# The down projection's two pairs that open a chunk: seven block products instead of eight

## What was changed

Pairs DOWN and DOWN + 4 leave the list of plain pairs. They use operands 0 to 6 (four blocks and three sums, as the other seven-product pairs do) in place of all four blocks for themselves and the sums for the pairs after them; the fourth block (number 7) is no longer loaded, since no product of seven takes it. Operands 0 to 5 are loaded in the pair in front, each as the place that it takes is freed, and number 6 at the start of the pair. The high parts of 0 to 2 and the low parts of 0 and 1 are made in the pair in front, the others in the pair itself. `add_copy`, which adds ScalarE's copies to the results of the first chunk, now also runs in pair DOWN + 4, where `down_out` did plain additions.

```diff
@@ -50,7 +50,7 @@
 EIGHT = ((0, 0, 0, True), (4, 0, 1, True), (1, 1, 0, False), (5, 1, 1, False), (0, 7, 0, True), (4, 7, 2, True), (1, 6, 0, False),
          (5, 6, 2, False))
 
-PLAIN = (0, 1, PB, PA) + tuple(range(OUT, UP)) + (UP,) + tuple(DOWN + 4 * c for c in range(NCHUNK))
+PLAIN = (0, 1, PB, PA) + tuple(range(OUT, UP)) + (UP,)
 
 
 def plain(p):
@@ -213,7 +213,7 @@
     OP_ORDER.append([(n, q) for n, q in ((0, "a"), (3, "a"), (1, "a"), (0, "b"), (7, "a"), (1, "b"), (7, "b"), (6, "a"), (6, "b"),
                                          (3, "b"), (2, "w"), (5, "w"), (4, "w")) if summed(g) or n in (0, 1, 6, 7)])
 for g in range(5, GENS):
-    OP_ORDER.append([(n, "w") for n in (0, 1, 7, 6, 2, 3, 5, 4)])
+    OP_ORDER.append([(n, "w") for n in range(7)])
 OP_BASE = [sum(len(o) for o in OP_ORDER[:g]) for g in range(GENS + 1)]
 PART = {"w": slice(0, KP), "a": slice(0, KP - 1), "b": slice(KP - 1, KP), **{str(k): slice(k, k + 1) for k in range(KP)}}
 
@@ -804,22 +804,18 @@
             def load_chunk(g, n):
 
                 at, c = op_place(g, n), g - 5
-                sp.wait_ge(s_product, place_freed(FIRST_PAIR[g] if n == 4 else FIRST_PAIR[g] - 1, at))
-                if n in (0, 1, 6, 7):
-                    k, half = {0: (0, 0), 1: (1, 0), 7: (0, 1), 6: (1, 1)}[n]
+                sp.wait_ge(s_product, place_freed(FIRST_PAIR[g] - 1, at))
+                if n in (0, 1, 6):
+                    k, half = {0: (0, 0), 1: (1, 0), 6: (1, 1)}[n]
                     if n == 0:
                         for i in range(2):
                             sp.wait_ge(s_g_out[i], 16 * 4 * (c + 1))
-
-                        sp.wait_ge(s_raw, 32 * (FIRST_PAIR[g] + 1))
                     sp.dma_start(lo_f[at][:], g_spill[KT * c:KT * c + KT].rearrange("(j k) p t -> k p j t", k=2)[k]
-                                 [:, :, half * QT:half * QT + QT]).then_inc({0: s_b11_in, 1: s_r_in[1], 7: s_r_in[0], 6: s_r_in[2]}[n], 16)
+                                 [:, :, half * QT:half * QT + QT]).then_inc({0: s_b11_in, 1: s_r_in[1], 6: s_r_in[2]}[n], 16)
                 else:
                     i = T_PLACES.index(n)
                     if n == 2:
                         sp.wait_ge(s_gt_out, 16 * KP * (c + 1))
-
-                        sp.wait_ge(s_raw, 32 * (FIRST_PAIR[g] + 2))
                     sp.dma_start(lo_f[at][:], t_spill[c, i].rearrange("j p t -> p j t")).then_inc(s_t_in[i], 16)
 
             def load_g(g):
@@ -1053,10 +1049,10 @@
                     store_t(f // 2)
                 for g in range(5, GENS):
 
-                    if p == FIRST_PAIR[g] - 1 and j == 0 and n in (1, 2, 5):
-                        load_chunk(g, {1: 0, 2: 1, 5: 7}[n])
-                    if p == FIRST_PAIR[g] and (n, j) in ((0, 1), (2, 0), (2, 2), (3, 0), (5, 0)):
-                        load_chunk(g, {(0, 1): 6, (2, 0): 2, (2, 2): 3, (3, 0): 5, (5, 0): 4}[n, j])
+                    if p == FIRST_PAIR[g] - 1 and j == 0 and n:
+                        load_chunk(g, n - 1)
+                    if p == FIRST_PAIR[g] and (n, j) == (0, 1):
+                        load_chunk(g, 6)
                 if (p, n, j) == (NPAIR - 2, 3, 0):
 
                     for k in range(2):
@@ -1251,7 +1247,7 @@
             def operand_hi(g, n, part):
                 j, first, at = PART[part], FIRST_PAIR[g], op_place(g, n)
                 if g or n == 2:
-                    act.wait_ge(s_product, place_freed(lead(g) if n == op_place(g, 7) else first - 1, at))
+                    act.wait_ge(s_product, place_freed(lead(g) if n == op_place(g, 7) and g < 5 else first - 1, at))
                 if g == 0:
                     if n < 2:
                         act.wait_ge(s_hf, normed_count(SPLIT, 0, n))
@@ -1515,9 +1511,9 @@
                 todo = ()
                 for g in range(5, GENS):
                     if p == FIRST_PAIR[g] - 1:
-                        todo = {(4, 2): (0,), (5, 2): (1,)}.get((n, j), ())
+                        todo = {(4, 2): (0,), (5, 2): (1,), (6, 3): (2,)}.get((n, j), ())
                     if p == FIRST_PAIR[g]:
-                        todo = {(0, 2): (7,), (1, 2): (6,), (4, 2): (2,), (5, 2): (3,), (6, 2): (5,), (6, 3): (4,)}.get((n, j), ())
+                        todo = {(0, 2): (3,), (1, 1): (4,), (2, 2): (5,), (3, 2): (6,)}.get((n, j), ())
                     for m in todo:
                         operand_hi(g, m, "w")
                     todo = ()
@@ -1617,12 +1613,12 @@
                 for k, n in slots(p):
                     for j in range(4):
                         if (k, j) == (0, 0):
-                            if p and plain(p - 1) and stage(p - 1) != "out" and p <= DOWN + 1:
+                            if p and plain(p - 1) and stage(p - 1) != "out":
                                 quadrant_out(p - 1, Q22)
                             for m in left_over(p):
                                 weight_hi(p, m)
                         if j == 0 and stage(p) != "out":
-                            if plain(p) and p <= DOWN and k in (3, 4, 7):
+                            if plain(p) and k in (3, 4, 7):
                                 quadrant_out(p, {3: Q11, 4: Q21, 7: Q12}[k])
                             if not plain(p) and k in (1, 3, 5):
                                 copied(p, k // 2)
@@ -1862,16 +1858,6 @@
                 out = destination(p, q)
                 dve.tensor_tensor(out, out, MADE[q][0][:], ALU.add).then_inc(s_xadd, 1)
 
-            def down_out(p, q):
-
-                n, region = {Q11: (2, 0), Q21: (3, 1), Q12: (6, 0), Q22: (7, 2)}[q]
-                dve.wait_ge(s_product, product_count(p, n))
-                if q == Q11:
-                    dve.wait_ge(s_comb, 4 * p)
-                dve.wait_ge(s_x1_in[p - DOWN - 4], 16)
-                out = two(destination(p, q))
-                dve.tensor_tensor(out, out, reg[region][:, :, 0:HB], ALU.add).then_inc(s_comb, 1)
-
             def tile_sums(f):
 
                 j = f // 2
@@ -2098,9 +2084,7 @@
                     if p == FIRST_PAIR[g] - 1:
                         lows = {(5, 1): (0,), (6, 2): (1,)}.get((n, j), ())
                     if p == FIRST_PAIR[g]:
-                        lows = {(0, 3): (7,), (1, 3): (6,), (4, 3): (2,), (5, 3): (3,), (6, 3): (5,)}.get((n, j), ())
-                    if p == FIRST_PAIR[g] + 1:
-                        lows = {(0, 3): (4,)}.get((n, j), ())
+                        lows = {(0, 1): (2,), (1, 0): (3,), (2, 1): (4,), (3, 1): (5,), (4, 1): (6,)}.get((n, j), ())
                     for m in lows:
                         operand_lo(g, m, "w")
                 for g in range(5):
@@ -2212,8 +2196,6 @@
                     combine(p, Q12)
                 elif stage(p) == "out":
                     residual_out(p, Q22)
-                elif p == DOWN + 4:
-                    down_out(p, Q22)
 
             def base(p, k, n, j):
                 kind = stage(p)
@@ -2229,8 +2211,6 @@
                 if plain(p):
                     if kind == "out" and j == 0 and k in (3, 4, 7):
                         residual_out(p, {3: Q11, 4: Q21, 7: Q12}[k])
-                    if p == DOWN + 4 and j == 0 and k in (3, 4, 7):
-                        down_out(p, {3: Q11, 4: Q21, 7: Q12}[k])
                     if kind == "pb" and j == 2 and k in (3, 4, 7):
                         gate_b(p, {3: Q11, 4: Q21, 7: Q12}[k])
                 else:
@@ -2242,9 +2222,9 @@
                         if n == 5:
                             add_residual(p, Q22)
                             add_residual(p, Q21)
-                    if p > DOWN + 4 and (n, j) in ((1, 2), (3, 2)):
+                    if p >= DOWN + 4 and (n, j) in ((1, 2), (3, 2)):
                         add_copy(p, Q11 if n == 1 else Q12)
-                    if p > DOWN + 4 and (n, j) == (5, 0):
+                    if p >= DOWN + 4 and (n, j) == (5, 0):
                         add_copy(p, Q22)
                         add_copy(p, Q21)
                     if j == 0 and n in (2, 5, 6):
```

## The program it belongs to

```python
def conv_ffn(h, w_up, w_conv, b_conv, w_down, conv_state):
    up = h @ w_up
    a, val = jnp.split(up, 2, axis=-1)
    ...
    out = (jax.nn.gelu(c) * val) @ w_down
    return out, a_ext[:, -(CONV_W - 1):]
...
    f, conv_new = conv_ffn(rms_norm(x, ln_ffn_g[l]), w_up[l], w_conv[l], b_conv[l], w_down[l], conv_state)
    x = x + f
y = rms_norm(x, ln_final_g)
```

## The kernel as it stood

| | before |
|---|---|
| median of 3 runs, us | 1627.47 (1627.44 to 1630.19) |
| profiled execution, us | 1628.09 |
| its span, us | 1626.3 |
| TensorE (matmuls) busy | 1607.0 us, 99% |
| VectorE busy | 1141.3 us, 70% |
| ScalarE busy | 711.0 us, 44% |
| granted TensorE clock, mean | 0.999 |
| chain that ended last | 92% TensorE, 3% VectorE, 3% DMA |

### One profiled run, no edit

One profiled execution on the slowest core, in us unless ns is written; L12 is line 12 of the kernel. 1 busy time (PEld: TensorE's weight loads), 2 busy tenths in 40 slices (PEclk: granted clock), 3 DMA queues, 4 the chain that ended last, 5 costly groups with the idle time before them and its releaser, 6 DMA issues.

```text
span 1626.3 us, 32456 instructions
## 1 busy us (share of the span) xinstructions
PE 1607.0 (99%) x12909; PEld 1571.6 (97%) x12909; DVE 1141.3 (70%) x2028; ACT 711.0 (44%) x1310; POOL 76.1 (5%) x145
## 2 busy tenths in 40 slices
PE   8999999999999999999999999999999999999997
PEld 8999899999999999999999999999999999999997
DVE  7666565656567869696625888888888776757566
ACT  8434454454444436463434534433343345434312
POOL 2000000000001000001112100000000000100001
PEclk9999999999999999999999999999999999999999
DMA  9354343443437774746742233333323227566312
GB/s 289 123 166 139 101 128 113 118 132 107 142 96 233 220 224 163 250 141 158 174 142 95 60 110 105 108 107 108 100 97 100 80 81 265 135 205 180 105 71 112
DMA packets 272490, 227.05 MB, mean 140 GB/s; under 512 B 43343, under 2 KB 223379, under 8 KB 272339
## 3 DMA queue, kind: packets, MB, share of 16 engines
q1 hardware_dynamic: 137891, 149.98, 27.6%
q10 hardware_dynamic: 131056, 66.07, 14.5%
q0 software_dynamic: 3392, 8.91, 3.2%
HBM read 150.56 MB, written 74.36 MB: 138 GB/s over the span
## 4 chain that ended last, share of the span: by engine, by line
PE 92%; DVE 3%; DMA 3%; issue 1%; ACT 1%; SPq 0%; ACTq 0%; POOLq 0%; DVEq 0%; POOL 0%
PE ps L2395 80%; PE ps L2623 3%; PE ps L2485 2%; PE ps L2660 1%; PE ps L2515 1%; PE ps L2543 1%; DVE op_lo L1730 1%; PE ps L2503 1%; PE ps L2520 1%; DMA raw<-in_w_in_dram 1%; DMA raw<-in_w_pa_dram 1%; DVE w_lo L1686 1%; DMA xt<-in_x_prompt_dram 1%; PE ps L2533 0%; PE ps L2505 0%
## 5 line engine op out<-in xcount | busy, mean ns | idle before, releaser
L2395 PE MATMUL ps<-op_hi,w_hi 128*128 128x272 f32 x3672 | 770.6, 291 | 4.4 <-DVE r L1851 1.4
L2395 PE MATMUL ps<-op_hi,w_lo 128*128 128x272 f32 x3672 | 759.5, 288 | 0.0
L2395 PE MATMUL ps<-op_lo,w_hi 128*128 128x272 f32 x3672 | 757.2, 288 | 0.0
L2395 PEld LDWEIGHTS ps<-op_hi,w_hi 128*128 128x128 f32 x3672 | 575.4, 188 | 15.6 <-issue 12.9
L2395 PEld LDWEIGHTS ps<-op_lo,w_hi 128*128 128x128 f32 x3672 | 576.8, 188 | 0.0
L2395 PEld LDWEIGHTS ps<-op_hi,w_lo 128*128 128x128 f32 x3672 | 573.5, 189 | 0.0
L1686 DVE TENSOR_TENSOR w_lo<-raw,w_hi 128x512 fp32r<-128x512 f32 x256 | 173.9, 698 | 161.0 <-ACT w_hi L1249 160.8
L1249 ACT ACTIVATE w_hi<-raw 128x512 fp32r<-128x512 f32 x256 | 153.6, 625 | 127.9 <-PE ps L2395 83.3
L1336 ACT ACTIVATE u<-ps 128x544 f32<-128x544 f32 x106 | 66.0, 623 | 227.1 <-PE ps L2395 227.1
L1249 ACT ACTIVATE w_hi<-w_f 128x512 fp32r<-128x512 f32 x159 | 95.5, 626 | 36.2 <-DVE w_f L1706 22.0
L1686 DVE TENSOR_TENSOR w_lo<-w_f,w_hi 128x512 fp32r<-128x512 f32 x159 | 105.0, 685 | 8.0 <-ACT w_hi L1249 7.5
(11 more groups left out here) (208 smaller groups left out, 1529.1 us busy)
## 6 DMA issues: line engine op xcount, KB each, us to landing
in_spill<-quad SPq DMA_DIRECT2D x88, 272.0 KB, 2.2
raw<-in_w_up_dram ACTq DMA_DIRECT2D x44, 512.0 KB, 4.7
raw<-in_w_in_dram ACTq DMA_DIRECT2D x42, 512.0 KB, 5.4
g_spill<-value_out SPq DMA_DIRECT2D x22, 544.0 KB, 2.7
t_spill<-t_buf SPq DMA_DIRECT2D x8, 1088.0 KB, 4.4
lo_f<-g_spill SPq DMA_DIRECT2D x8, 1088.0 KB, 5.7
lo_f<-t_spill SPq DMA_DIRECT2D x8, 1088.0 KB, 6.6
raw<-in_w_down_dram ACTq DMA_DIRECT2D x16, 512.0 KB, 5.1
```

Source lines behind the costliest of these rows:

```text
L2395: last = pe.matmul(out[:, h, 0:HB], (w_hi, w_lo)[a][place][:, j, :], (op_hi, op_lo)[b][at][:, j, HB * h:HB * h + HB], start=fresh and j == ...
```

## Timing with the edit

Slower: a run takes 0.54% more time than it did.

The changed kernel takes 1637.53 us against 1628.83 us (medians of 6 runs each), a ratio of 1.0054 with a 95% interval of 1.0040 to 1.0067: about 8.8 us more by the ratio, 8.7 between the medians. Two products of 3.0 us are gone, so some 15 us were lost against what the arithmetic saves.

The account below looks back on a forecast made before the run. TensorE was taken to bound the kernel, with VectorE coming late after the change and using up the 6.0 us saved. The terms +0.3, +2.9 and +0.5 sum to 3.7 us slower: 1631.2 us, range 1626.5 to 1635.0.

Parts of the forecast that it names:

- the 6.0 us saved: Both touched pairs: one product of 3.0 us less in each, all on the path if nothing else came late.
- VectorE's queue: Touched pairs: VectorE's work up to the second quadrant that the last product waits for, some 26.2 us, then 27 into the second pair.
- nothing is won: First touched pair: its last product ends at 24.4 us, against 24.1 before.
- the start of that queue: VectorE's queue counted from the earlier pair's second quadrant, which starts 5 us before the first touched pair starts.
- The term for the weights of the next pair: Next pair's weights, asked for only after the last split, 6 us into the pair, may cost another fraction: +0.5 us.
- Operand loads in time: Touched pairs: operand loads, about 3 us each, land in time.
- the three terms 0.3, 2.9 and 0.5: Added us: first touched pair +0.3, second +2.9 (both VectorE's queue), next pair's weights asked for late +0.5; sum 3.7.

## Looking back

### Why the prediction had the direction right and the size wrong

The forecast was 3.7 us slower (1631.2 us, at most 1635.0); it came out 8.8 us slower (1637.53 us). The figure of 1631.2 started from 1627.47 us, the median of three runs; with three more the kernel before stands at 1628.83, which is 1.4 of the 6.3 us between forecast and measurement.

**The main cause.** A pair done in seven products gives TensorE 3.0 us less to do and VectorE more: four sums of weights, three more splits, and the combinations and additions of ScalarE's copies, beside the seven operand low parts of 2.42 us each. VectorE, and no longer TensorE, sets the length of both pairs. With half of VectorE's low parts replaced by zeros from GpSimd, idle in both pairs (the low part left out there), and with loads and ScalarE unchanged, the kernel was 0.07% over the kernel before (-0.11 to +0.25%) instead of 0.54%: 7.7 us of the loss went. With the weights of the first touched pair asked for one step earlier as well, it was 0.26% faster than before (0.14 to 0.38%), another 5.4 us. Together that is about 13 of the 14.8 us that lie between the measured time and the 6.0 us saved. The 5.4 us is a difference of repeated times. In the two profiled executions the part of the kernel with the touched pairs differs by only 1.1 us, and in the first of them the weights were on the chain for only 9.07 us. Without the earlier request ten times lie between 1624.4 and 1639.2 us, with it nine lie between 1624.3 and 1628.3. This fits a request that takes away the late cases, but no trace shows that.

**VectorE's queue: right.** The prediction added up VectorE's work from the second quadrant (a quarter of a pair's result) of the pair in front to that of the touched pair, which TensorE's last product waits for. It came to 26.2 us for the first touched pair and 28.7 for the second (with 2.5 for the additions of ScalarE's copies), against 26.2 and 29.0 measured. That "nothing is won" in the first pair for this reason was right in kind. The pair's start was read 0.7 us too late, at 1362.4 instead of 1361.7 us, so the queue alone costs the first pair 1.0 us and not 0.3 over the kernel before.

**The step that failed first: the start of that queue.** The prediction took its start from the kernel before, and counted lateness only for the weights of the pair after; so it gave the first pair 0.3 us, where 3.4 were measured. The change had also dropped the wait that let the first operand load go only after the pair's own weights. Now 1.1 MB loads go out 0.2 us after the weights are asked for, and the weights stood for 11.45 us on the chain. VectorE idled 6.65 us on them and its queue began 2.5 us late. In a run where only the order of VectorE's work in the second pair was edited, this load stood for 13.98 us, 2.5 more, and the part of the kernel that holds the first pair was 2.5 us longer: between these two executions the lateness passed whole into the time. The Trainium skill, page DMA: Bandwidth & Descriptors, section Queues, rings and completion order, says that each DMA engine takes packets by turns from the queues that have work. The trace agrees in so far as these weights, on ScalarE's queue, took over twice the 5.1 us that is the kernel's median for such a load, while 1.1 MB loads were under way on SyncE's queue. Holding the operand loads back until the weights are in did not help (0.48% over, 0.28 to 0.68): the delay went on to the weights of the next pair.

**The second miss: the clock.** In the second pair the prediction gave 2.9 us and had no term for the clock; the trace shows 4.4. Of this, about 1.5 us is that the last product, after a wait of 2.88 us, ran partly at the lower clock: 24 matmuls in 4.5 us with a mean granted clock of 0.67, against 3.0 us. With two sums and one addition moved behind the quadrant, the wait was 1.27 us, the clock stayed at 1.00 and that part of the kernel was 3.1 us shorter, though only 1.9 us of work were moved. In the first pair a spell of the lower clock came too (0.64), but there VectorE's queue outlasted it.

**The term for the weights of the next pair** (0.5 us) has no room in the second pair of the changed kernel, where the queue and the clock make up the 4.4 us. It appears only when VectorE is relieved: then 3.3 us of waits remain there, behind that load.

**Operand loads in time: right.** No high part of an operand waited for its load in the changed kernel, though the loads had medians of 6.9 and 7.6 us from issue to landing where the prediction counted 3 us each.

**Sum of the measured execution:** around the first pair 1.0 (queue) + 2.5 (late weights) = 3.5, measured 3.4; around the second 2.9 (queue) + 1.5 (clock) = 4.4, measured 4.4. So the three terms 0.3, 2.9 and 0.5 (3.7 in all) measured 3.5, 4.4 and nothing (7.9). Of the 0.9 us between this and the 8.8, a part lies outside the span from the first to the last instruction: the changed kernel's six executions took 2.2 to 3.3 us beyond their span, while the kernel before took 1.8 in its profiled execution and in each of the 45 executions beside the experiments, so 0.4 to 1.5 us lie in neither pair. Why that part grew was not isolated. The weights' landing, which ranged from 9.1 to 14.0 us in runs with the same loads, moves the medians too.

### What to carry to other kernels

Before trading TensorE work for sums on another engine, add up that engine's in-order queue between the two points that TensorE waits for, not its busy share of a stage: VectorE was at 17.4 of 24.1 us in the pair and became the limit. A wait that seems to serve only order (load B after load A) may be what keeps a small urgent transfer ahead of large ones; when it is dropped, ask for the urgent one earlier. And moving an excess to the next engine in the chain (here ScalarE) only moved the queue; the idle one (GpSimd) was the one that showed what the change was worth.

### What was not expected of the hardware

- TensorE's granted clock falls to the lower of its two levels (0.50 in a window, 1.2 of 2.4 GHz) after short waits in an otherwise solid stretch. In the part of these runs that holds the touched pairs it fell after waits of 2.00, 2.13, 2.32, 2.33, 2.88, 4.52 and 4.80 us and stayed at 1.00 after waits of 1.27, 1.54, 1.75 and 1.88 us. One product behind a wait of 2.00 to 2.88 us then took 4.5 to 4.6 us instead of 3.0 to 3.3; behind the wait of 4.52 us, at 0.50, 26 matmuls took 6.0 us.
- The same 1 MB of weights, asked for at the same point, held the chain for 9.07, 11.45, 13.92 and 13.98 us in four runs that load the same.
- GpSimd's fill of 128x1088 float32 took 1.00 to 1.02 us each time, and VectorE's halved operand part 1.28 us beside it, little over half of the 2.42 us of a whole one.
